# Hybrid convolution and sparse-attention block: the halo's two parts summed by a matmul, the shifts on one queue, the gated product two tiles earlier

**Trace summary.** How to read it: one execution, slowest core, us unless ns; L and a number is a source line. 1 busy time by engine, 2 the same in 40 slices (tenths; PEclk the granted TensorE clock), 3 DMA queues, 4 the chain that set the end, 5 groups by cost and what they waited for, 6 DMA issues and landing times.

```text
span 297.0 us, 4091 instructions; the slowest of 8 cores (290.6 to 297.0 us)
## 1 busy us (share of the span) xinstructions
PE 270.3 (91%) x1465; PEld 226.8 (76%) x1465; DVE 218.9 (74%) x303; ACT 180.5 (61%) x288; POOL 98.0 (33%) x73
## 2 busy tenths in 40 slices
PE   2998499999999989999499799989999999999991
PEld 2888389999988956657488777758888888888980
DVE  2799989511293086775777974999999999989934
ACT  4888314125004454865476586889887878787833
POOL 0668997409510856566907500000000000000000
PEclk9999959999999999999979999999999999999997
DMA  7994113794599697847591895679999999999401
GB/s 164 307 268 132 38 35 94 203 288 139 147 262 284 165 312 179 216 137 166 155 294 64 229 278 202 204 236 265 307 327 329 314 336 325 334 336 317 194 1 71
DMA packets 23644, 64.23 MB, mean 216 GB/s; under 512 B 3525, under 2 KB 6341, under 8 KB 23624
## 3 DMA queue, kind: packets, MB, share of 16 engines
q1 hardware_dynamic: 23184, 63.44, 71.4%
q10 hardware_dynamic: 440, 0.54, 0.6%
HBM read 60.81 MB, written 0.52 MB: 207 GB/s over the span
## 4 chain that ended last, share of the span: by engine, by line
PE 73%; DVE 13%; issue 5%; DMA 4%; ACT 2%; SPq 1%; DVEq 0%; ACTq 0%
PE psum L962 18%; PE psum L964 17%; PE psum L963 17%; PE psum L1089 5%; DVE xBlo L1387 4%; PE psum L1143 3%; PE psum L1199 3%; DMA raw<-w_s 3%; PE psum L1064 2%; PE psum L1214 2%; DMA halo_low<-halo_in 2%; PE psum L1215 2%; DVE rstd L1393 2%; PE psum L1223 1%; SPq L500 1%
## 5 line engine op out<-in xcount | busy, mean ns | idle before, releaser
L700 ACT ACTIVATE rhi<-raw 128x1024 fp32r<-128x1024 f32 (+1 forms) x83 | 85.0, 1050 | 32.2 <-PE psum L964 29.5
L1367 DVE TENSOR_TENSOR rlo<-raw,rhi 128x1024 fp32r<-128x1024 f32 x70 | 82.4, 1220 | 3.9 <-ACT rhi L700 2.3
L594 POOL TENSOR_TENSOR rlo<-raw,rhi 128x1024 fp32r<-128x1024 f32 (+1 forms) x21 | 49.6, 2372 | 43.4 <-ACT rhi L700 32.3
L962 PE MATMUL psum<-rhi,vhi 128*128 128x512 f32 (+1 forms) x96 | 36.4, 379 | 1.3 <-issue 1.3
L964 PE MATMUL psum<-rhi,vlo 128*128 128x512 f32 (+1 forms) x96 | 35.7, 372 | 0.0
L963 PE MATMUL psum<-rlo,vhi 128*128 128x512 f32 (+1 forms) x96 | 35.7, 372 | 0.0
L962 PE MATMUL psum<-xBhi,wshi 128*128 128x320 f32 x64 | 21.1, 330 | 5.3 <-DVE xBlo L1387 5.3
L1627 DVE TENSOR_TENSOR ptlo<-psum,pthi 128x512 fp32r<-128x512 f32 (+1 forms) x28 | 18.7, 685 | 6.5 <-ACT pthi L858 6.3
L858 ACT ACTIVATE pthi<-psum 128x512 fp32r<-128x512 f32 (+1 forms) x28 | 16.2, 606 | 11.1 <-PE psum L1199 6.8
L1414 DVE TENSOR_TENSOR tmp<-psum,rstd 128x640 f32<-128x640 f32 (+1 forms) x10 | 6.9, 710 | 21.1 <-PE psum L964 21.1
L962 PEld LDWEIGHTS psum<-rhi,vhi 128*128 128x128 f32 x96 | 18.1, 188 | 5.1 <-ACT vhi L906 2.1
(11 more groups left out here) (239 smaller groups left out, 631.1 us busy)
## 6 DMA issues: line engine op xcount, KB each, us to landing
raw<-w_gate SPq DMA_DIRECT2D x22, 512.0 KB, 12.3
raw<-w_up SPq DMA_DIRECT2D x22, 512.0 KB, 12.0
raw<-w_d SPq DMA_DIRECT2D x22, 512.0 KB, 16.5
raw<-w SPq DMA_DIRECT2D x8, 512.0 KB, 6.8
raw<-w_o SPq DMA_DIRECT2D x8, 512.0 KB, 5.1
raw<-x_b SPq DMA_DIRECT2D x8, 320.0 KB, 5.4
raw<-w_s SPq DMA_DIRECT2D x8, 256.0 KB, 6.0
raw<-w_q SPq DMA_DIRECT2D x4, 512.0 KB, 6.1
```

The lines of the kernel that those rows point to most:

```text
L594: pool.tensor_tensor(dst, raw_of(p, n), as_f32(hi), ALU.subtract).then_inc(lo_pool, 1)
L700: act.activation(dst, raw_of(p, n), ACT.Copy).then_inc(w_hi, 1)
L962: pe.matmul(out, s_hi, m_hi_, start=start, stop=False)
L1367: dve.tensor_tensor(dst, raw_of(p, n), as_f32(hi), ALU.subtract).then_inc(lo_dve, 1)
```

**Starting point.**

| | before |
|---|---|
| median of 3 runs | 299.66 us |
| profiled execution, its own time | 298.77 us |
| span of its slowest core (core 5) | 297.0 us |
| spans of the cores | 290.6 to 297.0 us |
| granted TensorE clock, median of each die | 0.979, 0.973 |
| busy: PE, DVE, ACT, POOL | 91%, 74%, 61%, 33% |

**Reference program.**

```python
def _short_conv(b_gate, c_gate, h, conv_w):
    u = c_gate * h
    up = jnp.pad(u, ((0, 0), (CONV_K - 1, 0), (0, 0)))     # CONV_K = 3
    S = u.shape[1]
    conv = sum(conv_w[i] * up[:, i:i + S] for i in range(CONV_K))
    return b_gate * conv

u = _rmsnorm(h, norm1_g[l])
proj = u @ w_in[l]
cb, cc, ch, q, kc, vc, ksl, vsl, kw, vw, g = jnp.split(proj, _split_points(), axis=-1)
conv_out = _short_conv(cb, cc, ch, conv_w[l])              # (1, 1024, 512)
nsa_out = _nsa(...)                                        # 8 heads of 64
mixed = jnp.concatenate([_rmsnorm(conv_out, gn_conv_g[l]), _rmsnorm(nsa_out, gn_nsa_g[l])], axis=-1)
h = h + mixed @ w_out[l]
u2 = _rmsnorm(h, norm2_g[l])
h = h + (jax.nn.silu(u2 @ w_gate[l]) * (u2 @ w_up[l])) @ w_down[l]
return _rmsnorm(h, norm_f_g)
```

**Patch.** The low and high rows of the halo are added by a float32 matmul with `fold2`, a 4 x 2 matrix of zeros and ones: one behind the scores that stand ahead of `ch`'s first piece, one ahead of `cb`'s second piece. ScalarE reads the first sum from PSUM and scales it (`halo_c`), VectorE reads the second from PSUM and multiplies. The transfers of the low rows and the two additions on VectorE are gone. The shift by two moves from ScalarE's queue, behind tile 2, to the sync queue, and the next weights' loads come behind the halo's shifts. The gated product stands behind tile 15.

```diff
-CONV_AT = 17
-SHIFT_AT = 2
+CONV_AT = 15
...
             sp.wait_ge(u_ok, 1)
             shift(sp, u1, 1)
-            for r in range(LATE + 2, LATE + 4):
-                load(("r", r))
+            shift(sp, u2, 2)
             sp.wait_ge(u_ok, 2)
             shift_halo(sp, u1, 1)
-            for r in range(LATE + 4, LATE + 8):
+            shift_halo(sp, u2, 2)
+            for r in range(LATE + 2, LATE + 8):
                 load(("r", r))
...
+            pool.memset(fold2[:, :], 0.0).then_inc(own_fold, 1)
...
+            for d in range(2):
+                pool.wait_ge(own_fold, d + 1)
+                pool.affine_select(out=fold2[:, :], in_=fold2[:, :], compare_op=ALU.not_equal, fill=1.0,
+                                   base=-HALO * d, pattern=[[-1, HALO]], channel_multiplier=1).then_inc(own_fold, 1)
...
             act.activation(halo_in[0:2 * HALO, 0, :], psum[0:2 * HALO, 7, :], ACT.Copy).then_inc(conv_c, 1)
-            act.wait_ge(conv_c, 2)
-            act.dma_start(halo_low[0:HALO, 0, :], halo_in[HALO:2 * HALO, 0, :]).then_inc(halo_out[0], 16)
             exps(2, False)
+            act.wait_ge(halo_mm, 1)
+            act.activation(halo_c[0:HALO, :], psum[0:HALO, 7, :], ACT.Copy, scale=inv_halo[0:HALO, :])\
+                .then_inc(halo_ok, 1)
...
             act.activation(halo_in[0:2 * HALO, 1, :], psum[0:2 * HALO, 4, :], ACT.Copy).then_inc(conv_c, 1)
-            act.wait_ge(conv_c, 3)
-            act.dma_start(halo_low[0:HALO, 1, :], halo_in[HALO:2 * HALO, 1, :]).then_inc(halo_out[1], 16)
...
                 probs_hi(kt)
-                if kt == SHIFT_AT:
-                    act.wait_ge(u_ok, 2)
-                    shift(act, u2, 2)
-                    shift_halo(act, u2, 2)
...
+            def halo_sum(n):
+                pe.wait_ge(conv_c, n + 2)
+                if n == 0:
+                    pe.wait_ge(own_fold, 3)
+                pe.matmul(psum[0:HALO, (7, 4)[n], :], fold2[0:2 * HALO, :], halo_in[0:2 * HALO, n, :], start=True,
+                          stop=True).then_inc(halo_mm, 1)
+
+            def after_selected():
+                scores_selected(2)
+                halo_sum(0)
+
             dense("ch", psum[:, 5, :], own_hi, own_lo, psum[0:2 * HALO, 4, :],
-                  between=[(0, lambda: scores_selected(2)), (1, lambda: scores_others(2)),
+                  between=[(0, after_selected), (1, lambda: scores_others(2)),
                            (2, lambda: scores_selected(3)), (3, lambda: scores_others(3))])
-            pe.wait_ge(conv_c, 2)
-            dense("cb", psum[:, 7, :], own_hi, own_lo)
+            pe.wait_ge(halo_ok, 1)
+            dense("cb", psum[:, 7, :], own_hi, own_lo, between=[(1, lambda: halo_sum(1))])
...
-                    pe.wait_ge(u_ok, 1)
-                    pe.wait_ge(conv_c, 3)
+                    pe.wait_ge(u_ok, 2)
...
             for j in (2, 3):
-                if j == 3:
-                    add_halo(0)
                 masked_selected(j)
...
                 .then_inc(u_ok, 1)
-            dve.wait_ge(conv_c, 3)
-            add_halo(1)
-            settle()
+            dve.wait_ge(halo_mm, 2)
+            dve.wait_ge(halo_ok, 1)
             dve.wait_ge(u_ok, 1)
-            dve.scalar_tensor_tensor(uh[0:HALO, :], halo_in[0:HALO, 0, :], inv_halo[0:HALO, :], halo_in[0:HALO, 1, :],
-                                     ALU.mult, ALU.mult).then_inc(u_ok, 1)
+            dve.tensor_tensor(uh[0:HALO, :], psum[0:HALO, 4, :], halo_c[0:HALO, :], ALU.mult).then_inc(u_ok, 1)
```

More of the change, by code:

```diff
@@ L243, in hymba_block @@
         fold = small("fold", [P, HD])
+        fold2 = small("fold2", [P, HALO])
         ones = small("ones", [P, P])
@@ L337, in hymba_block @@
         halo_in = at("halo_in", kib(R_Y, 28), [P, 2, CONV])
-        halo_low = at("halo_low", kib(R_XB, 6), [P, 2, CONV])
+        halo_c = at("halo_c", kib(R_XB, 22), [P, CONV])
         raw = [at(f"raw{n}", kib(R_RAW, 4 * n), [P, PIECE]) for n in range(4)] \
@@ L387, in hymba_block @@
         conv_sum, stored_act = sem("conv_sum"), sem("stored_act")
-        halo_out, wgt_ok = [sem("halo_out0"), sem("halo_out1")], sem("wgt_ok")
+        halo_mm, halo_ok, wgt_ok = sem("halo_mm"), sem("halo_ok"), sem("wgt_ok")
         fin_dve = sem("fin_dve")
-        own_dve, own_pool = sem("own_dve"), sem("own_pool")
+        own_dve, own_pool, own_fold = sem("own_dve"), sem("own_pool"), sem("own_fold")
         block = ctx.enter_context(nc.Block())
@@ L1591, in _ @@
             w_hi_of(ch[3])
-            def add_halo(n):
-                dve.wait_ge(halo_out[n], 16)
-                did(dve.tensor_tensor(halo_in[0:HALO, n, :], halo_in[0:HALO, n, :], halo_low[0:HALO, n, :], ALU.add))
             for j in (2, 3):
-                if j == 3:
-                    add_halo(0)
                 masked_selected(j)
```

**Forecast.** TensorE was taken as the path where the change acts and as pacing later stages. 299.7 - 1.7 (gap 3.7 less 2.0 of new TensorE work) - 1.8 (tap sums) - 0.3 (clock) = 295.9 us, range 293.2 to 298.6 us.

**Outcome.** New time over old: 0.9943, so faster.

The changed kernel takes 0.9943 of the time before, 95% interval 0.9915 to 0.9971: 1.7 us less of 299.7 us (0.57%), where 3.8 us had been forecast. Some executions of every kernel run with a lower clock on one die (cores 0 to 3 or 4 to 7) or both and take some per cent longer; ratios and times here are of the others, and of these slower ones only cores that kept their clock are used. The eleven times left of the changed kernel go from 296.5 to 299.8 us, median 297.3 us; the sixteen of before have a median of 299.4 us.

A forecast was written before the change was run, and what follows sets the result against it.

The forecast's parts named there:

- The gap of 3.7 us ahead of the first values: Ahead of the first `ptlo`, TensorE's 3.73 us of idle time behind the halo's sum and `uh` would go: 3.7 us less.
- The price on TensorE, 2.0 us: Two new float32 matmuls of 512 columns, 0.9 us each, plus some 0.5 us of waiting, partly recovered: 2.0 us more.
- some 0.5 us ... partly taken from waits that follow: On TensorE, the wait for the first copy of the halo: some 0.5 us, partly taken from later waits.
- The tap sums before 158 us, worth 1.8 us: On GpSimd, shifts issued some 6 us sooner would end the tap sums before 158 instead of 163 us: 1.8 us less.
- the second half of the same step: GpSimd splits weights earlier, no longer beside `nsa`, behind which TensorE waited 1.51 us; 1.5 to 2 us, gated product included.
- The clock, 0.3 us: In the later stages, paced by TensorE, a shorter loss of clock after the gap: 0.3 us less.
- The rival, 301.5 us from shifts that still land at 157 us: Late shifts make the product behind tile 15 hold VectorE some 3 us: 301.5 us; slower by over 1% had chance 0.05.

**Why the gain was under half of the forecast.**

The change makes the kernel 1.7 us faster (ratio 0.9943, 0.9915 to 0.9971) because adding the halo's two parts by a matmul takes a transfer and two additions out of VectorE's list. That removes a gap of 3.6 us on TensorE, ahead of the first matmul with the values, from five of the eight cores, and with it a lower clock behind the gap that cost 1.5 us. It puts 3.0 us of new matmuls and waiting on TensorE on the same cores. Together these cores take 1.9 us less from the first scores to the residual's last sum (90.3 instead of 92.2 us), and they had set the time. The three cores without the gap take 0.5 to 3.0 us more. The forecast was 3.8 us: 3.7 us for the gap, 2.0 us of new TensorE work against it, 1.8 us from earlier tap sums (GpSimd's sums of the convolution's three taps), 0.3 us from the clock. Point by point:

**The gap of 3.7 us ahead of the first values: right.** On the five cores that had it, the stretch from the turning of tile 0 (the first of the 28 tiles of probabilities) to the first matmul with the values fell from 5.6 us to 2.1 us. The halo's product `uh` now takes 0.68 us from PSUM and ends ahead of tile 0. What the forecast left out is that the gap was not on every core: three of eight took 2.1 to 3.0 us before. There VectorE waited 1.5 to 2.8 us for the halo's transfer instead of 3.4 to 5.1 us, and on two of them formed `uh` in 0.74 us instead of 2.7 us. It counts all the same, since the time is that of the slowest core, and the slowest cores were those with the gap. With the old sum and only the new order of shifts and product, three cores had the gap again (5.7 to 6.9 us for that stretch), two of them set the time, and the kernel took 298.5 and 299.8 us, beside 299.4 and 300.1 us before the change on the same chip.

**The price on TensorE, 2.0 us: mis-sized; it was 2.9 us.** From the first scores to tile 0 the cores took 41.6 us on average instead of 38.7 us (3.0 us more on the five cores with the gap). The matmuls were sized well: 0.94 us each, 0.9 forecast. What failed is the wait of "some 0.5 us ... partly taken from waits that follow". TensorE waited 0.70 us for ScalarE's copy, and no wait follows that could take it up: from there to tile 0 TensorE has no idle time, before or after the change. Two sums and the wait are 2.6 us; the last 0.3 us are little gaps in the row of matmuls around the sums, which the forecast did not have. With the matmuls cut to 8 of 512 columns, which leaves the halo's other columns unsummed, the stage was 40.0 us and the kernel took 295.81 us (one time), so 1.6 us are columns. This step is 0.9 us of the miss.

**The tap sums before 158 us, worth 1.8 us: this step failed.** The forecast had the shifts issued, and so landing, some 6 us sooner, since `uh` is ready 5.7 us sooner. On the slowest core of each trace the last shift was issued at 148.6 us, where it was 148.3 us before (146.7 and 146.5 us on average over the eight cores), and the tap products started at 157.39 us instead of 157.86 us. Over the eight cores the last step of the sums started at 158.8 to 161.7 us, 159.7 on average, where it was 157.7 to 161.7 us, 160.0 on average. With the new order alone the tap products started 2.4 us sooner on average; in the whole change TensorE, and with it `u`, is 2.9 us later, and that takes it back. What holds the shifts up is the shift by one, which brings down 127 partitions. Behind it the transfers of every core fell to 26 GB/s, one sixteenth of the 405 GB/s reached a few microseconds later, and 254 KB at that rate are an estimated 9.8 us. On the sync queue the shifts behind it are held up already in their issue: on core 3 two took 3.5 us and the two halo rows another 3.5 us. In the Trainium skill, "DMA: Bandwidth & Descriptors", section "Why a DMA increments its semaphore by 16 and not by 1", a transfer is spread over the largest number of engines, up to 16, that divides its partitions, so that 127 partitions use one; the trace agrees, with the plateau of 26 GB/s and with what removed it. Sent as 126 rows and one row, the plateau was gone and the tap products started at 148.8 instead of 155.0 us.

**And earlier tap sums are worth nothing on average: the second half of the same step failed too.** The forecast took 1.5 to 2 us from the 1.51 us that TensorE waited behind the slow sum `nsa` on core 5. That wait was 0 to 1.6 us over the cores before, 0.9 on average, and 0 to 2.5 us after, 0.7 on average. With the shift in two parts the sums' last step started 7 us behind tile 0 on every core instead of 13 to 17 us, `nsa` took 0.42 us, and TensorE waited for it on no core, all as the forecast wanted it; yet from tile 0 to the residual's last sum the cores took 48.6 us on average, against 48.7 us. Other waits took the place of that one: ahead of the values of an early tile TensorE waited 1.2 us instead of 0.5 us, since GpSimd's tap sums now ran beside VectorE's small operations there, and ahead of a later tile 0.8 us on all cores, where it had been 0.4 us or less on the four cores that had waited over 0.5 us for `nsa`. Only the two cores on which the sums had been late enough to hold up the gated product with `cb` (by 1.3 and 1.8 us) gained 2 us; the six others lost up to 0.8 us.

**The parts of the change.** With the shifts' queue, the loads' order and the product's place put back, and so only the matmul sum left, the stretch from the first scores to the residual's last sum is 90.3 us on average, as with the whole change, and the kernel took 298.0 and 298.3 us beside 299.4 and 300.1 us of the kernel before on the same chip. The longest core of a die took 295.1 us on average, 2.7 us less than before; with the new order alone it was 296.8 us, 0.9 us less. So the matmul sum is the gain. The order brings a little when it stands alone and nothing beside the sum, as far as 295.3 us for the whole change, not measured in the same series, can be set against 295.1 us.

**The clock, 0.3 us: it was 1.5 us, and hid a part of the miss.** On each of the five cores with the gap the granted clock was half of full speed for a while behind it; on the slowest (core 5) it was 0.92 of 2.4 GHz between 143 and 165 us, after an idle time of 3.73 us, and in the changed kernel 1.00 in the same window on the slowest core. From tile 0 to the residual's last sum TensorE's time without its idle time was 46.7 to 47.8 us on these five cores and 45.6 to 45.7 us on the three others; after the change it is 45.4 to 45.6 us on seven cores, and 47.0 us on core 0, the only one whose clock fell there. The rest of their idle time stayed what it was (2.7 us on average before, 2.8 us after). So the sum of the forecast by what was measured on these cores is 3.6 - 3.0 - 0.1 + 1.5 = 2.0 us, and had the clock been worth only the 0.3 us, the gain would have been some 0.8 us. That the gain comes as near as it does is luck.

**The three cores without the gap** kept their clock, and yet their tiles took 31.5 to 32.1 us before, and take 29.9 to 30.1 us on two of them after (32.6 us on core 0, where the gated product was held up). There GpSimd's splitting ran beside VectorE's weights of the softmax: on core 2 a 24-column operation took 1.88 us and a second 0.86 us, after the change 0.87 and 0.18 us, and TensorE waited 2.15 us for the `ptlo` behind them, then 0.48 us. It is these waits that got shorter there.

**The rival, 301.5 us from shifts that still land at 157 us: half true.** They did land there on cores 0 and 1, and there the gated product behind tile 15 held VectorE 1.3 and 1.8 us. The hold-up was smaller than the 3 us assumed and touched two cores of eight.

**What stays open.** Why the halo's small transfer lands 1.5 to 5.1 us late on one core or another was not varied. An interval for the sum alone and for the narrow matmuls was not obtained, so these rest on stages on eight cores, on spans of single dies, and on two times and one. The last part of the kernel, from the residual's last sum to the last scaling, was 96.7 us on all cores in the one profile of before, and up to 98.2 us on single cores after. The same came in every variant, also in the one without the matmul sum (98.0 us), so it is not taken for an effect of the change; with one profile of before it cannot be excluded. In the changed kernel's core 0 a load of `w_d` that landed late stands on the chain there:

```profile
259.08 20.51 DMA raw<-w_d
```

**What to carry to other kernels.**

A gap on the path is worth its length only less what the replacement puts on the engine that paces the stage; a wait put there is paid in full when that engine has no idle time behind it that could take it up. A gap can also cost clock behind it, so read how long the same work takes behind the gap and without it. On several cores, read a stage on all of them before adding up: the gap, the late transfer and the gain each were on some cores only, and the time is that of the worst. Before taking an engine's wait as a gain, ask which wait comes next: here it vanished on every core and two others grew. Before moving a transfer forward to have it land sooner, look at the rate at which it lands; a flat stretch at one sixteenth of the usual rate says that the transfer, not its place in the queue, is to be changed, and whether its early landing starts another engine beside a busy one is to be asked next.

**What the runs showed of the hardware that was not expected.**

- Behind a shift by one partition (127 rows of 2 KB within SBUF) the core's transfers fell to 26 GB/s, and the issues of two small transfers on the same queue took 3.4 to 4.3 us together; with the shift sent as 126 rows and one row they took 1.3 us.
- With a GpSimd instruction beside them, VectorE operations on operands in SBUF took up to several times as long: an operation of 24 columns with a constant 0.45 to 2.05 us instead of 0.16 us, a product of 24 columns 0.86 us instead of 0.18 us, an addition of 256 columns up to 2.53 us instead of 0.42 us. The reciprocal of 24 columns stayed at 0.30 us and `ptlo`, which reads one operand from PSUM, at 0.67 to 0.69 us. The halo's product of two rows took 0.74 to 2.86 us with its operands in SBUF and 0.68 us on all cores with one in PSUM, though GpSimd ran beside it. The Trainium skill, "GPSIMD Engine Reference", section "Key points", has GpSimd share its SBUF interfaces with VectorE, in contention with VectorE instructions of two SBUF inputs or in a two-port mode; the durations of the products and the addition agree, which have two inputs in SBUF when they are long. The operation with a constant has one, and no run here shows why it was long.
- A float32 matmul of 512 columns with only 4 rows and 2 columns of weights held TensorE 0.94 us, and one of 8 columns 0.12 us.
- A gap of 3.7 us on TensorE was followed by half the granted clock on all five cores that had it; the same matmuls then took 1.1 to 2.2 us more (46.7 to 47.8 us instead of 45.6 us for the work from tile 0 to the residual).
